# The plain one-hot rows of a gate matrix, made by GpSimd in place of VectorE

**Trace summary.** The page is one execution under the profiler, slowest core; times in us unless marked ns, Lnnn a source line. Parts: engine busy times, 40 slices in busy tenths (PEclk is TensorE's granted clock), DMA queues, the critical chain, the costliest instruction groups (busy, mean ns, idle before and its releaser), DMA issues.

```text
span 1224.5 us, 27046 instructions
## 1 busy us (share of the span) xinstructions
PE 1179.1 (96%) x8948; PEld 1105.9 (90%) x8948; DVE 862.8 (70%) x1964; ACT 589.6 (48%) x1105; POOL 125.8 (10%) x136
## 2 busy tenths in 40 slices
PE   7999999999799999999999999998999999999996
PEld 7984786767699999999899999998999999999995
DVE  3421124436678889898764899996888888888885
ACT  4433662443344544443445455554555555555553
POOL 4014000012000010014410000001011011011000
PEclk9999875699899999999999999999999999999999
DMA  9827311003334687779997445447888888888871
GB/s 329 264 67 293 138 70 69 1 2 114 110 113 133 201 293 245 229 238 390 376 367 247 145 140 149 137 146 228 277 275 267 275 277 268 275 276 266 279 230 39
DMA packets 96681, 252.07 MB, mean 206 GB/s; under 512 B 11136, under 2 KB 44976, under 8 KB 96096
## 3 DMA queue, kind: packets, MB, share of 16 engines
q1 hardware_dynamic: 82160, 195.81, 48.3%
q0 software_dynamic: 14480, 55.75, 13.5%
HBM read 231.46 MB, written 22.12 MB: 207 GB/s over the span
## 4 chain that ended last, share of the span: by engine, by line
PE 86%; DMA 7%; DVE 2%; ACT 2%; issue 1%; SPq 0%; POOL 0%; ACTq 0%; DVEq 0%; POOLq 0%
PE ps L489 22%; PE ps L491 21%; PE ps L490 21%; DMA activations<-u_out 5%; PE ps L879 5%; PE ps L585 3%; DMA ring<-in_w_in_dram 2%; PE ps L612 1%; PE ps L732 1%; PE ps L825 1%; PE ps L718 1%; PE ps L704 1%; PE ps L814 1%; PE ps L694 1%; PE ps L810 1%
## 5 line engine op out<-in xcount | busy, mean ns | idle before, releaser
L1235 DVE TENSOR_TENSOR w_lo<-ring,w_hi 128x512 fp32r<-128x512 f32 (+1 forms) x458 | 388.7, 850 | 149.2 <-ACT w_hi L932 133.4
L932 ACT CAST w_hi<-ring 128x512 fp32r<-128x512 f32 (+1 forms) x460 | 346.0, 752 | 125.8 <-PE ps L491 106.2
L489 PE MATMUL ps<-h_hi,w_hi 128*128 128x256 f32 (+1 forms) x1152 | 340.3, 295 | 10.3 <-DVE w_lo L1235 5.4
L491 PE MATMUL ps<-h_hi,w_lo 128*128 128x256 f32 (+1 forms) x1152 | 326.9, 284 | 0.0
L490 PE MATMUL ps<-h_lo,w_hi 128*128 128x256 f32 (+1 forms) x1152 | 324.5, 282 | 0.0
L489 PE MATMUL ps<-y_hi,w_hi 128*128 128x256 f32 x1024 | 290.7, 284 | 4.7 <-DVE y_lo L1662 4.7
L490 PE MATMUL ps<-y_lo,w_hi 128*128 128x256 f32 x1024 | 290.4, 284 | 0.0
L491 PE MATMUL ps<-y_hi,w_lo 128*128 128x256 f32 x1024 | 290.4, 284 | 0.0
L489 PEld LDWEIGHTS ps<-h_hi,w_hi 128*128 128x128 f32 x1152 | 218.4, 190 | 15.8 <-issue 5.4
L490 PEld LDWEIGHTS ps<-h_lo,w_hi 128*128 128x128 f32 x1152 | 218.4, 190 | 0.0
L491 PEld LDWEIGHTS ps<-h_hi,w_lo 128*128 128x128 f32 x1152 | 217.5, 189 | 0.0
(11 more groups left out here) (339 smaller groups left out, 1449.9 us busy)
## 6 DMA issues: line engine op xcount, KB each, us to landing
ring<-in_uT_dram SPq DMA_DIRECT2D x128, 512.0 KB
ring<-in_v_dram SPq DMA_DIRECT2D x128, 512.0 KB
activations<-u_out SPq DMA_DIRECT2D x128, 128.0 KB
a_in<-activations SPq DMA_DIRECT2D x128, 128.0 KB, 3.7
ring<-in_w_in_dram SPq DMA_DIRECT2D x22, 512.0 KB
kvs<-in_cache_sb_dram POOLq DMA_DIRECT2D x16, 512.0 KB, 7.0
ring<-in_w_q_dram SPq DMA_DIRECT2D x16, 512.0 KB
ring<-in_w_out_dram SPq DMA_DIRECT2D x8, 512.0 KB
```

The lines of the kernel that those rows point to most:

```text
L489: mm(out, hi, hi_, start=start, stop=False)
L491: return mm(out, lo, hi_, start=False, stop=stop)
L932: nc.scalar.copy(w_hi[slot][:, x], ring[:, ring_slot, x]).then_inc(part_hi, 2 if half is None else 1)
L1235: V.tensor_tensor(w_lo[slot][:, x], ring[:, ring_slot, x], w_hi[slot][:, x].bitcast(F32), ALU.subtract).then_inc(part_lo[ring_slot], 2 if ...
```

**Old kernel.**

- median of 3 timed runs: 1233.31 us (1229.87 to 1240.8)
- profiled execution, its own time: 1226.2 us
- its span: 1224.5 us
- mean granted TensorE clock: 0.963
- PE busy / DVE busy / ACT busy / POOL busy: 1179.1 / 862.8 / 589.6 / 125.8 us
- chain that ended last, by engine: PE 86%, DMA 7%, DVE 2%, ACT 2%
- one-hot matmuls, first to last start: 681.7 to 828.1 us
- 700 to 828 us: PE / DVE / ACT / POOL busy: 128.00 / 127.80 / 69.12 / 0.00 us, granted clock 1.00, DMA share 0.48
- 900 to 1200 us (down projection): the same: 300.00 / 248.88 / 160.84 / 27.44 us, granted clock 1.00, DMA share 0.81

**Computes.**

```python
def peer_chunk(h, w_q, sub_keys, u_tab, v_tab):
    C = h.shape[0]
    q = (h @ w_q).reshape(C, PEER_HEADS, 2, D_KEY // 2)
    s = jnp.einsum('cphd,phkd->cphk', q, sub_keys).astype(jnp.float32)
    s1, i1 = lax.top_k(s[:, :, 0], PEER_TOPK)
    s2, i2 = lax.top_k(s[:, :, 1], PEER_TOPK)
    cand = (s1[..., :, None] + s2[..., None, :]).reshape(C, PEER_HEADS, PEER_TOPK * PEER_TOPK)
    cidx = (i1[..., :, None] * N_KEYS + i2[..., None, :]).reshape(C, PEER_HEADS, PEER_TOPK * PEER_TOPK)
    top_s, top_i = lax.top_k(cand, PEER_TOPK)
    e = jnp.take_along_axis(cidx, top_i, axis=-1)
    g = jax.nn.softmax(top_s, axis=-1)
    a = jax.nn.gelu(jnp.einsum('cpkd,cd->cpk', u_tab[e], h)).astype(jnp.float32)
    return jnp.einsum('cpk,cpkd->cd', (g * a).astype(v_tab.dtype), v_tab[e])
```

**Modification.** GpSimd makes `one_b`, one tensor_scalar compare with a pointer scalar for each token, 256 in all, where VectorE made a pair's two with one broadcast tensor_tensor compare, 128 in all. GpSimd waits on `g_mm` itself and counts its own semaphore `two_ready`; TensorE waits for both. VectorE's `one_ready` now comes with the second `one_a` of a pair. The compares stand in GpSimd's queue between the `urow` and the `vrow` gathers.

```diff
@@ block.gpsimd
-            at_slot = lambda k: bass.IndirectOffsetOnAxis(ap=expert[:, k:k + 1], axis=0)
+            at_slot = lambda j: bass.IndirectOffsetOnAxis(ap=expert[:, j:j + 1], axis=0)
             pool.wait_ge(ix_ready, 1)
-            for k in range(SLOTS):
-                if k >= 4:
-                    pool.wait_ge(u_dot, k - 3)
-                nc.gpsimd.indirect_dma_start(urow[:, k % 4, :], None, u_rows, at_slot(k)).then_inc(ug_in[k % 4], 16)
+            for j in range(SLOTS):
+                if j >= 4:
+                    pool.wait_ge(u_dot, j - 3)
+                nc.gpsimd.indirect_dma_start(urow[:, j % 4, :], None, u_rows, at_slot(j)).then_inc(ug_in[j % 4], 16)
+            pool.wait_ge(rt_slot, 3)
+            for j in range(DT // 2):
+                pool.wait_ge(g_mm, j + 1)
+                for t in range(2):
+                    at_t = slice(2 * j + t, 2 * j + t + 1)
+                    ins = nc.gpsimd.tensor_scalar(one_b[j % 2][:, t, :], k("iota"), slotT[:, 1, at_t], None, ALU.is_equal)
+                ins.then_inc(two_ready, 1)
             v_rows = v.rearrange("j p d -> (j p) d")
...
@@ block.tensor
                         pe.wait_ge(one_ready, 16 * i + (4 * r + q + 1))
+                        pe.wait_ge(two_ready, 16 * i + (4 * r + q + 1))
@@ block.vector
                         for t in range(2):
                             at_t = bass.ds(32 * i + (t0 + t), 1)
-                            V.tensor_scalar(one_a[:, q % 2, t, :], k("iota"), slotT[:, 0, at_t], slotT[:, 2, at_t],
-                                            ALU.is_equal, ALU.mult)
-                        V.tensor_tensor(one_b[q % 2][:, :, :], k("iota").unsqueeze(1).to_broadcast([128, 2, 128]),
-                                        slotT[:, 1, bass.ds(32 * i + t0, 2)].unsqueeze(2).to_broadcast([128, 2, 128]),
-                                        ALU.is_equal).then_inc(one_ready, 1)
+                            ins = V.tensor_scalar(one_a[:, q % 2, t, :], k("iota"), slotT[:, 0, at_t],
+                                                  slotT[:, 2, at_t], ALU.is_equal, ALU.mult)
+                        ins.then_inc(one_ready, 1)
```

More of the change, by code:

```diff
@@ L322, in trunk @@
         rt_exp_in, rt_exp, rt_pick, rt_t, rt_slot = map(sem, ("rt_exp_in", "rt_exp", "rt_pick", "rt_t", "rt_slot"))
-        u_act, one_ready, g_mm, g_sb = map(sem, ("u_act", "one_ready", "g_mm", "g_sb"))
+        u_act, one_ready, two_ready, g_mm, g_sb = map(sem, ("u_act", "one_ready", "two_ready", "g_mm", "g_sb"))
         spill = [sem(f"spill{r}") for r in range(2)]
@@ L462, in _ @@
             pool.dma_start(keys[:, :, :], keysT).then_inc(keys_in, 16)
-            at_slot = lambda k: bass.IndirectOffsetOnAxis(ap=expert[:, k:k + 1], axis=0)
+            at_slot = lambda j: bass.IndirectOffsetOnAxis(ap=expert[:, j:j + 1], axis=0)
             pool.wait_ge(ix_ready, 1)
-            for k in range(SLOTS):
-                if k >= 4:
-                    pool.wait_ge(u_dot, k - 3)
-                nc.gpsimd.indirect_dma_start(urow[:, k % 4, :], None, u_rows, at_slot(k)).then_inc(ug_in[k % 4], 16)
+            for j in range(SLOTS):
[9 more added lines that the diff above has]
+                ins.then_inc(two_ready, 1)
             v_rows = v.rearrange("j p d -> (j p) d")
[L471 to L474, removed]
+            for j in range(SLOTS):
+                if j >= 2:
+                    pool.wait_ge(v_acc, j - 1)
+                nc.gpsimd.indirect_dma_start(vrow[:, j % 2, :], None, v_rows, at_slot(j)).then_inc(vg_in[j % 2], 16)
         @block.tensor
```

**After the run.** Slower: a run takes 2.3% more time than it did.

The changed kernel takes 1263.0 us (median of 4 runs) where the kernel before took 1235.14 us in the same comparison: the ratio is 1.0228, with a 95% interval of 1.0174 to 1.0282. It is slower by some 28 us. One of its four runs, 1282.21 us, fell in a slower state of the chip, and counts in the median but not in the ratio.

The account below looks back on a forecast made before the run. TensorE was taken to bound the gate stage at 1.15 us a pair. From 1233 us, full blocking would lose 64 x 0.54 = 35 us (1268); half blocked loses 17, giving 1250 us, range 1229 to 1300.

Parts of the forecast that it names:

- TensorE sets the pace, and a lighter VectorE gives nothing back.: In the gate stage TensorE paces at 1.15 us a pair; a lighter VectorE alone gives at most 1 or 2 us.
- One compare takes 0.35 us, a pair 0.85 us with its semaphores.: GpSimd in the gate stage: 0.35 us a compare, 0.70 a pair, some 0.85 with semaphores, within TensorE's 1.15.
- GpSimd and VectorE collide, and half of what is shared is blocked.: Gate stage: VectorE's pointer-scalar operations and two-input w_lo collide with GpSimd's reads; half blocked, the kernel loses 17 us.
- The strongest way to the other side: Gate stage: engines overlap, GpSimd's 0.85 us hides under TensorE's 1.15, time stays 1233 us; chance 0.42 within 1%.
- The gathers of `vrow`, behind the compares in GpSimd's queue, cost nothing.: Down projection: gathers move behind the compares, but their first consumer comes after two tiles, so they cost nothing.
- The sum: Gate stage, two pairs: 1.64 + 4 x 0.30 = 2.84 us, 35 us lost; with half blocked, 17 us.

**Why the prediction was right in its direction and range, and where it missed.**

The change slows the kernel (ratio 1.0228, interval 1.0174 to 1.0282, 1263.0 us) because GpSimd's 256 compares became the pace of the gate stage, 2.78 us for two pairs of tokens where TensorE needs 2.30, and because one compare in four has to wait out VectorE's subtraction `w_lo`. With that subtraction replaced by a one-input instruction of the same length and everything else kept, the kernel took 1232.26 us, level with the kernel before (ratio 1.0021, 0.9975 to 1.0067), and the stage fell from 176.8 to 147.0 us. Neither part costs much alone: with the subtraction left in place and compares of 64 columns, which take 0.41 to 0.47 us each, the kernel took 1232.58 us (ratio 0.9986, 0.9959 to 1.0014). The loss is the collision with `w_lo` on an engine that has no time to spare.

Point by point:

- *TensorE sets the pace, and a lighter VectorE gives nothing back.* Right. With the compares left out of both engines after the first two pairs, and VectorE idle for 0.55 us in every 2.30, the kernel took 1236.02 us (ratio 1.0021, 0.9991 to 1.0052), and the stage 146.4 us, as before. That VectorE was busy all through this stage in the kernel before was no proof that it bound.
- *One compare takes 0.35 us, a pair 0.85 us with its semaphores.* Missed by two thirds. Undisturbed compares start 0.58 us apart, 1.16 us for a pair where TensorE needs 1.15, so the slack that the prediction counted on was not there. The bounds came from a memset and from an eighth of a pass over 1024 values, and an eighth of a long instruction holds only an eighth of what each instruction costs whatever its size. Comparing 64 columns in place of 128 gave 0.41 us in the pairs whose first compare starts clear of `w_lo` and 0.47 us in the others. By these, 64 values cost 0.17 or 0.11 us (2.7 or 1.7 ns a value), and 0.24 to 0.36 us stay, whatever the size (estimates from two sizes). Comparing with a constant left the starts 0.59 us apart, so what stays isn't the pointer scalar's. The Trainium skill, "GPSIMD Engine Reference", section 3.1, puts a value at 1.8 cycles of a 1.2 GHz clock at best, which makes an estimate of 1.5 ns. The 1.7 to 2.7 ns from the runs here lie above it.
- *GpSimd and VectorE collide, and half of what is shared is blocked.* The collision was there, but one of its two partners and its size were off. VectorE's subtraction `w_lo` does block GpSimd: a compare that began 0.20 us into it took 1.00 us, and the four starts lay 0.63, 0.99, 0.58 and 0.58 us apart. Against 4 x 0.58 = 2.32 us that meeting costs 0.41 us; another 0.05 us falls on the compare before it, which meets both an `one_a` and the start of `w_lo`. The forecast had 2.57 us for two pairs: 2.30 and half of what 1.64 of VectorE and 1.20 of GpSimd, one after the other, would exceed it by. The chip gave 2.78, from 2.32 of GpSimd and 0.46 of waiting. The short compare and the blocking model were both wrong and partly made up for each other, which is luck: the same sum with the measured compare would have given 2.30 + (1.64 + 2.32 - 2.30) / 2 = 3.13 us for two pairs and some 1286 us. The other partner, VectorE's scaled one-hot compares `one_a`, was expected to collide and hardly did: with `w_lo` replaced it took 369 ns beside the compares, 345 without them, and GpSimd paid nothing. The Trainium skill, "SBUF — State Buffer", section "Who interferes with whom", says that a VectorE instruction with two SBUF inputs contends with a GpSimd instruction that reads SBUF, and that issue order decides who blocks. The traces agree that this two-input instruction contends, though no run separates its second input from its 512 writes. On the order they agree in part. The compare that began during `w_lo` waited while `w_lo` took 678 ns, no longer than alone, and with short compares `w_lo`, which began during one (742.82, in the compare from 742.62 to 743.13), took 724 ns against 685. But in the changed kernel `w_lo` also begins 0.22 us before the end of a running compare (743.06, and 742.63 + 0.65) and pays nothing for it, and a short compare that began in the last 0.18 us of a `w_lo` (743.36) took 0.53 us like those that did not.
- *The strongest way to the other side: GpSimd hides under TensorE and the time stays.* That is what the kernel does once `w_lo` is out of the way, at 1232.26 us, but with no room at all: GpSimd is busy 120 of 120 us, at 2.31 us for two pairs against 2.30. With the pair at 0.85 us, as predicted, the same collisions would have found slack to fall into: with 64 columns (a pair in 0.92 to 0.94 us, `w_lo` in place) the kernel took 1232.58 us. So a collision cost time only since the compares already filled the whole period.
- *The gathers of `vrow`, behind the compares in GpSimd's queue, cost nothing.* Missed by about 2 us. The first two now go out when the gate stage ends (858.56 and 859.88 us), together with the first loads of the down projection's activations, and VectorE waits 5.75 us for those loads where it waited 2.70 us. TensorE's idle time ahead of its first product there is 6.5, 6.4, 6.0 and 6.0 us in the four profiled kernels that issue the gathers so late, and 4.7 and 4.2 us in the two that issue them early. The prediction asked only when the gathered rows are needed, not what the transfers meet. That the gathers delay the loads is read from this coincidence; moving them alone wasn't tried. Beyond that the down projection keeps its pace, 2502 matmuls in 300 us, 2503 before.
- *The sum.* 17 us were forecast and some 28 measured, at 30.4 us in the stage of the profiled runs. The sum also used 0.30 us for a compare where the text had settled on 0.35; with 0.35 it would have been 1.64 + 1.40 = 3.04 us, 24 us lost and 1257.

The profile's own attribution misled here. It put TensorE's 18.1 us of waiting down to `one_a`, since the last `one_a` and the last compare end within 0.12 us of each other (744.38 and 744.26). But the `one_a` that ends there is for the next pair, as VectorE makes a pair once the pair two before it is multiplied. The `one_a` of the pair that TensorE waits for ended at 743.14 (742.51 + 0.63), 1.24 us before the weight load of 744.38, and its compare 0.12 us before. With GpSimd taken out and VectorE unchanged the wait was gone. What gave it away in the trace is the engine with no idle time: GpSimd, busy 120.00 of 120 us.

What stays open: whether it is `w_lo`'s second input or its 512 writes that block GpSimd. The run that took it out changed both.

**What to carry to other kernels.**

Work moved to an idle engine pays only if the engine it leaves bound the stage, and it must fit the stage's period on the new one with room for waiting: 2.32 us of compares in a period of 2.30 turned every 0.41 us of waiting into lost time, while four compares in 1.9 us left room for it. Instructions that stand behind the moved work in the same queue move too: ask what their transfers will meet, and not only when their data is needed. Price a small GpSimd instruction by a row of the same small size, not by a share of a large one. Where one wait holds several semaphores, look for the engine without idle time before you believe the releaser that is named.

**What the runs showed of the hardware that was not expected.**

- A GpSimd compare of 128 x 128 f32 with a scalar: 0.58 us from start to start, 0.41 to 0.47 us for 64 columns; VectorE made both compares of a pair in one instruction in 0.33 us (start to start) before.
- A compare that met VectorE's 128x512 two-input subtraction took 1.00 us in place of 0.60, while the subtraction kept its 0.68. Beside a 128x512 sum over one input (0.67 us) the compares kept 0.60.
- With a constant operand the shortest compare reads 0.53 us in place of 0.59, yet the starts stay 0.59 us apart: on GpSimd the distance of starts is the cost, and the duration in the row isn't all of it.
